# A decoder trunk step on eight cores: first weights in two parts, value copies ahead of sums, own tokens fetched behind the key/value weights

## The chip, the cores and the metric

The kernel runs on the 8 cores of one Trainium2 chip, each with its own 128 tokens of the prompt and one decode sample; the cores do not talk to each other. The metric is the device time of the slowest core, in microseconds. TensorE is called PE here, VectorE DVE, ScalarE ACT, GpSimd POOL and SyncE SP.

## The reference

One hybrid layer and a final norm, in float32, for 1024 prompt tokens and 8 decode samples:

```python
hn = rmsnorm(x, g_mix)
proj = hn @ w_in                       # q, k, v, o (512 columns each), 8 gates, u (512)
h_cell, C1, n1, m1 = mlstm_chunkwise(q, k, v, gates, C0, n0, m0)
h_m = head_rmsnorm(h_cell, g_head) * sigmoid(o)
p = (multiscale_pool(u) @ w_pool) * pool_scale
x = x + concat(h_m, p) @ w_out
h2 = rmsnorm(x, g_ffn)
x = x + (silu(h2 @ w_gate) * (h2 @ w_up)) @ w_down      # D_FF 2816
y = rmsnorm(x, g_final)
```

The state of the mLSTM at a core's first token depends on the keys, values and gates of all tokens before it.

## The kernel before

Each core works out the keys, values and gates of all 896 possible earlier tokens itself, in seven tiles of 128 ("hist" tiles 0 to 6, those that don't exist are padded), then those of its own tile. The contraction of 1024 runs over KT = 8 chunks of 128. Precision comes from splitting: `kv_hi` is the weight chunk times g_mix rounded to fp32r (ACT, function `hi`), `kv_lo` the rest (DVE, `lo`); tokens are split in the same way into `xh_mov` (ACT `hist_hi`, POOL `hist_lo`; the first two k chunks of tiles 0 and 1 apart, in `first_hi` and `first_lo`). A tile and chunk is nine matmuls: three pairs (tokens hi with kv_hi, tokens lo with kv_hi, tokens hi with kv_lo) of one with 512 columns and two with 260.

PE takes tiles 0 and 1 together, chunk by chunk, as the weights come in, so that each chunk serves two tiles. Then tiles 2 to 6 one by one. Two sets of three PSUM banks alternate; tile j may begin when ACT has copied the keys (`hist_keys`) and DVE the gates and values (`hist_gates`, `hist_values`) of tile j - 2. In between PE sums squares of the tokens over the partitions (`sum_squares`, fed by ACT `hist_square` and DVE `hist_sum`, all through one buffer `sq`), and the same for the own tokens (`own_sq` on ACT, `own_ssq` on DVE, a matmul with ones on PE, `own_std` on ACT, then `own_xn`, `hn` on DVE).

Every engine works through its own instructions in the order in which the code is written, and a wait on a semaphore holds all that stands behind it. All loads go out from SP, in the order of the code: one queue. The weights of the key/value stage are eight chunks of 516 KB (`load_chunk(0..7)`), hist tile 2 onwards share three buffers.

Behind the key/value stage come the units for q, u and o (matmuls with `hn`, plain float32, which the profile shows as two records per matmul), the state, the output projection (L1273 of the profile), the FFN with 22 gate/up pairs (L1052) and the down projection (L1326). The squares of the residual x and of the final x are summed over the partitions by matmuls with a matrix of ones, one per 128 channels (`row_squares`, L1292), into one PSUM bank. ACT then takes the root of it, for which another function table must be loaded after sigmoid.

The copy of the own values into `v_tok` (DVE) stands behind the four scalings of `v_hist` and behind `s_diag`:

```python
dve.wait_ge(kv_done, HT + 1)
dve.tensor_copy(v_tok[:, :, 0:P], ps[:, V_BANK, :]...).then_inc(ev["v_by_tok"], 1)
```

## Time and profile before

| what | value |
|---|---|
| time, median of 3 runs | 296.45 us (296.05 to 297.21) |
| the profiled execution's own time | 296.99 us |
| its span on the slowest core (core 2) | 295.3 us |
| spans of the eight cores | 292.7 to 295.3 us |
| PE busy, of the span | 280.1 us, 95% |
| DVE, ACT, POOL busy | 104.5, 63.8, 34.2 us |
| moved by DMA | 56.70 MB, mean 192 GB/s |

A timeline row of the profile has the start, the time, the engine and line, the operation and its tiles; in square brackets how long the engine had been idle and who released it. Several equal instructions stand in one row (x6). PEclk is the TensorE clock granted by the chip, 1.00 for 2.4 GHz and 0.50 for 1.2 GHz.

### The profile page before, as it was taken

Reading aid. Unit: us, or ns where it says so; the run is one execution under the profiler, and the core shown is the slowest. Engines: PE = TensorE matmul, PEld = TensorE weight load, DVE = VectorE, ACT = ScalarE, POOL = GpSimd, SP = SyncE. Lnnn points to the kernel's source line nnn. Section 1 sums busy time; section 2 is a strip of 40 time slices with the busy share of each in tenths; the row PEclk is TensorE's granted clock in tenths of the full one; section 3 lists DMA queues with packets and bytes.
Section 4 is the critical chain, followed back from the end, with each engine's and each line's share of the span. In section 5 each row is a group of like instructions: output and inputs, shape, how many; then the busy total and the mean of one; then the engine's idle time right before and its main releaser. Section 6 shows DMA issues by size and latency. Waiting matters only on the chain.

```text
span 295.3 us, 5642 instructions; the slowest of 8 cores (292.7 to 295.3 us)
## 1 busy us (share of the span) xinstructions
PE 280.1 (95%) x2155; PEld 267.0 (90%) x2155; DVE 104.5 (35%) x226; ACT 63.8 (22%) x125; POOL 34.2 (12%) x30
## 2 busy tenths in 40 slices
PE   6899699999999999999999999999999999999990
PEld 6788589999999888999999999999999999999980
DVE  0366935198431328142852142222233221000003
ACT  2666541241202201000314240000000110101012
POOL 2514351311000007101310000000000000000000
PEclk9799959999999999999999999999999999999998
DMA  6995240534120002999999999999999999500001
GB/s 166 265 324 191 71 143 2 214 127 156 49 98 0 0 2 82 217 343 313 354 333 356 138 161 331 311 328 351 331 332 329 287 341 344 210 0 2 0 2 72
DMA packets 17955, 56.70 MB, mean 192 GB/s; under 512 B 3332, under 2 KB 3592, under 8 KB 17928
## 3 DMA queue, kind: packets, MB, share of 16 engines
q1 hardware_dynamic: 17776, 55.80, 60.9%
q10 hardware_dynamic: 152, 0.53, 1.3%
q8 instruction: 18, 0.29, 0.4%
q14 instruction: 9, 0.07, 0.1%
HBM read 55.20 MB, written 1.12 MB: 191 GB/s over the span
## 4 chain that ended last, share of the span: by engine, by line
PE 88%; DMA 3%; DVE 3%; issue 2%; SPq 1%; ACT 1%; DVEq 0%; ACTq 0%
PE ps L1052 34%; PE ps L1125 29%; PE ps L1326 13%; PE ps L1273 5%; DMA ring<-w_kv 3%; PE ps L1204 2%; PE ps L1292 1%; DVE v_hist L879 1%; SPq L401 0%; PE ps L1160 0%; DVE kv_lo L708 0%; ACT L701 0%; ACT kv_hi L559 0%; PE ps L1061 0%; PE ps L1133 0%
## 5 line engine op out<-in xcount | busy, mean ns | idle before, releaser
L1125 PE MATMUL ps<-kv_hi,xh_mov 128*128 128x512 f32 x336 | 65.8, 333 | 5.0 <-DVE v_hist L744 2.8
L1125 PEld LDWEIGHTS ps<-kv_hi,xh_mov 128*128 128x128 f32 x336 | 54.3, 198 | 11.0 <-issue 5.8
L1052 PE MATMUL ps<-xn,more 128*128 128x129 f32 x448 | 50.7, 274 | 0.0
L1052 PEld LDWEIGHTS ps<-xn,more 128*128 128x128 f32 x448 | 50.3, 191 | 0.0
L1125 PE MATMUL ps<-kv_lo,xh_mov 128*128 128x512 f32 x168 | 37.1, 331 | 0.4 <-DVE kv_lo L708 0.2
L1125 PEld LDWEIGHTS ps<-kv_lo,xh_mov 128*128 128x128 f32 x168 | 28.9, 196 | 3.7 <-issue 1.1
L1052 PE MATMUL ps<-xn,ring 128*128 128x129 f32 x256 | 28.9, 274 | 0.0
L1052 PEld LDWEIGHTS ps<-xn,ring 128*128 128x128 f32 x256 | 28.7, 191 | 0.0
L1326 PE MATMUL ps<-hid,more 128*128 128x129 f32 x236 | 27.2, 274 | 0.0
L1326 PEld LDWEIGHTS ps<-hid,more 128*128 128x128 f32 x236 | 26.8, 191 | 0.0
L1028 DVE TENSOR_TENSOR gu<-ps,rstd 128x258 f32<-128x258 f32 x22 | 9.4, 427 | 45.4 <-PE ps L1052 44.9
L693 ACT ACTIVATE sig<-gu 128x129 f32<-128x129 f32 x22 | 6.9, 312 | 66.2 <-DVE gu L1028 66.2
L498 POOL TENSOR_TENSOR xh_mov<-xh_raw,xh_mov 128x1024 fp32r<-128x1024 f32 (+1 forms) x7 | 16.5, 2362 | 32.0 <-ACT xh_mov L566 32.0
L735 DVE TENSOR_REDUCE hist_ssq<-sq 128x128 f32<-128x1024 f32 x7 | 13.9, 1981 | 16.7 <-PE ps L1133 16.5
L1052 PE MATMUL ps<-hn,ring 128*128 128x129 f32 (+1 forms) x128 | 16.2, 283 | 0.5 <-DVE k_fm L889 0.5
L1052 PEld LDWEIGHTS ps<-hn,ring 128*128 128x128 f32 x128 | 15.3, 191 | 0.8 <-issue 0.8
L1037 DVE TENSOR_TENSOR x_own_sb<-ps,x_own_sb 128x129 f32<-128x129 f32 x8 | 2.3, 292 | 37.3 <-PE ps L1326 37.3
L708 DVE SCALAR_TENSOR_TENSOR kv_lo<-ring,vecs_sb,kv_hi 128x1032 fp32r<-128x1032 f32 x8 | 10.3, 1292 | 13.4 <-ACT kv_hi L559 13.3
L1273 PE MATMUL ps<-mix,more 128*128 128x129 f32 x128 | 14.6, 275 | 0.0
L1273 PEld LDWEIGHTS ps<-mix,more 128*128 128x128 f32 x128 | 14.4, 191 | 0.0
L1326 PE MATMUL ps<-hid,ring 128*128 128x129 f32 x116 | 13.4, 274 | 0.0
L1326 PEld LDWEIGHTS ps<-hid,ring 128*128 128x128 f32 x116 | 13.2, 191 | 0.0
(213 smaller groups left out, 254.4 us busy)
## 6 DMA issues: line engine op xcount, KB each, us to landing
more<-w_gu SPq DMA_DIRECT2D x28, 512.0 KB, 18.4
ring<-w_gu SPq DMA_DIRECT2D x16, 512.0 KB, 18.7
more<-w_down SPq DMA_DIRECT2D x11, 512.0 KB, 14.4
ring<-w_kv SPq DMA_DIRECT2D x8, 516.0 KB, 11.1
ring<-w_quo SPq DMA_DIRECT2D x8, 512.0 KB, 4.6
more<-w_out SPq DMA_DIRECT2D x8, 512.0 KB, 15.7
xh_raw<-x_hist SPq DMA_DIRECT2D x5, 512.0 KB, 3.3
ring<-w_down SPq DMA_DIRECT2D x5, 512.0 KB, 15.9
```

The source lines that it names most:

```text
L498: pool.tensor_tensor(xh_mov[j % 3][:, 1, ks], xh_raw[:, j % 3, ks], xh_mov[j % 3][:, 0, ks].bitcast(F32), ALU.subtract).then_inc(xh_lo, 1)
L693: act.activation(sig[:, f % 2, :], gu[:, f % 2, 0, :], ACT.Sigmoid).then_inc(sig_done, 1)
L708: dve.scalar_tensor_tensor(out=kv_lo[:, j], in0=raw_chunk(j), scalar=vec("g_mix", j), in1=kv_hi[:, j].bitcast(F32), op0=ALU.mult, op1=ALU. ...
L735: dve.tensor_reduce(hist_ssq[:, j % 2, :], sq_h.rearrange("p k t -> p t k"), AX.X, ALU.add).then_inc(xh_ssq, 1)
L879: dve.tensor_tensor(v_hist[:, j], v_hist[:, j], along(w_rel[:, j, :], P + 1), ALU.mult)\
L1028: dve.tensor_tensor(gu[:, s], ps[:, b:b + 2, 0:N], across(rstd2[:], 2), ALU.mult).then_inc(gu_norm, 1)
L1052: ins = pe.matmul(out, w[:, i, :], mov(k), start=begin and i == 0, stop=end and i == len(ks) - 1)
L1125: ins = pe.matmul(out, tokens(j, x, k), c(w[:, k]), start=first and x == 0 and w is kv_hi, stop=last and w is kv_lo)
L1204: ins = pe.matmul(nv[:, h // 2, h % 2, :], k_hist[:, j, h * P:(h + 1) * P], v_hist[:, j, h, :], start=j == 0, stop=j == HT - 1)
L1273: ins = pe.matmul(ps[:, OUT_BANK[n], 0:N], w[:, k, :], mix[:, k, :], start=begin and k == ks[0], stop=end and k == ks[-1])
L1292: return pe.matmul(ps[:, 6, 0:N], ones[:], sq2[:, n, :], start=n == 0, stop=n == KT - 1)
L1326: ins = pe.matmul(out, w[:, f - a, :], hid[:, f, :], start=f == 0, stop=f == FT - 1)
```

## The change

1. The first weight chunk is fetched in two parts (256 and 260 KB) from ACT's DMA queue, as ACT's first instructions; chunk 1 too is issued by ACT, behind its first rounding of tokens. ACT rounds the first part of chunk 0 when that has landed, and DVE takes the rest of chunk 0 in two parts. A small square root (`warm`) on ACT loads the function table at the start. PE's warm-up has 14 matmuls in place of 11. For chunk 0, PE alternates tiles 0 and 1 within each kind of pair.
2. SP fetches own tokens, gate weights, constants and hist tile 2 behind all weights.
3. On ACT and DVE the work on own tokens and gate weights moves behind the last weight chunk; DVE copies gates and values of tiles 0 and 1 ahead of the sums of squares, and in the later tiles ahead of `hist_sum` of the same turn. PE's matmul on the own squares moves from inside the pair of tiles 0 and 1 into tile 2, and the sums of hist squares (`SUMS_IN`) one tile later; tile 6 has the last two..
4. `v_tok` is copied after two of DVE's four scalings of `v_hist` (`WV_BREAK = 4`).
5. Of the eight squares, POOL adds the first seven (six additions of 128 x 129), and PE has two matmuls with ones in place of eight, for x (behind the first gate/up pair) and for y (at the end). The first gate product no longer waits for the last part of x until its eighth chunk.
6. Before the final squares, ACT does a small square root (`root`).

```diff
-        WARM_UP = 11
-        OWN_NORM_AFTER = 5
+        WARM_UP = 14
-        SUMS_IN = {2: (0,), 3: (1, 2), 4: (3,), 5: (4, 5), 6: (6,)}
+        SUMS_IN = {2: (), 3: (0, 1), 4: (2,), 5: (3, 4), 6: (5, 6)}
...
+            act.dma_start(raw_chunk(0)[:, 0:W], w_kv_d[0, :, 0:W]).then_inc(half_in, 16)
+            act.dma_start(raw_chunk(0)[:, W:KV], w_kv_d[0, :, W:KV]).then_inc(ring_in[0], 16)
+            act.wait_ge(*at("ones_set"))
+            act.activation(warm[:], eps[:], ACT.Sqrt).then_inc(ev["tables"], 1)
             first_hi(0)
+            act.dma_start(raw_chunk(1), w_kv_d[1]).then_inc(ring_in[1], 16)
             act.wait_ge(vecs_in, 16)
+            act.wait_ge(half_in, 16)
             hi(0)
...
-                if j == 2:
+                if j == 2:
+                    pe.wait_ge(*at("own_ssq"))
+                    pe.matmul(ps[:, 7, 0:E], ones[:], own_rstd[:], start=True, stop=True).then_inc(ev["own_ssq_sum"], 1)
+                elif j == 3:
                     pe.wait_ge(*at("own_std"))
...
+            def add_squares(made, total, added):
+                for n in range(1, KT - 1):
+                    pool.wait_ge(made, n + 1)
+                    if n > 1:
+                        pool.wait_ge(added, n - 1)
+                    pool.tensor_tensor(total[:], sq2[:, 0, :] if n == 1 else total[:], sq2[:, n, :], ALU.add).then_inc(added, 1)
...
-                return pe.matmul(ps[:, 6, 0:N], ones[:], sq2[:, n, :], start=n == 0, stop=n == KT - 1)
+            def sum_of_squares(total, made, added):
+                pe.wait_ge(added, KT - 2)
+                pe.matmul(ps[:, 6, 0:N], ones[:], total[:], start=True, stop=False)
+                pe.wait_ge(made, KT)
+                return pe.matmul(ps[:, 6, 0:N], ones[:], sq2[:, KT - 1, :], start=False, stop=True)
...
+                if j == WV_BREAK:
+                    dve.wait_ge(kv_done, HT + 1)
+                    dve.tensor_copy(v_tok[:, :, 0:P], ps[:, V_BANK, :].rearrange("p (h t) -> p h t", h=H))\
+                       .then_inc(ev["v_by_tok"], 1)
...
+                if n == 0:
+                    act.activation(root[:], eps[:], ACT.Sqrt).then_inc(ev["roots_loaded"], 1)
+                    act.wait_ge(x_added, KT - 2)
+                    act.wait_ge(*at("ffn_ssq"))
```

The next rows are the instructions in program order. First SP's queue from its third load on, before: `w_kv` are the weight chunks, `x_hist` with 256, 768 and 1024 columns are the first two k chunks of a tile, its other six, and a whole tile.

```order
L429 DMA ring<-w_kv 128x1032
L405 DMA xh_raw<-x_hist 128x256
L429 DMA ring<-w_kv 128x1032
L401 DMA xh_raw<-x_hist 128x768 x2
L429 DMA ring<-w_kv 128x1032
L445 DMA wg_raw<-w_g 128x64
L429 DMA ring<-w_kv 128x1032 x2
L448 DMA x_own_sb<-x_own 128x1152
L429 DMA ring<-w_kv 128x1032
L401 DMA xh_raw<-x_hist 128x1024
L451 DMA consts_sb<-consts 128x956
L429 DMA ring<-w_kv 128x1032 x2
```

The same place of the changed kernel:

```order
L411 DMA xh_raw<-x_hist 128x256
L407 DMA xh_raw<-x_hist 128x768
L435 DMA ring<-w_kv 128x1032
L407 DMA xh_raw<-x_hist 128x768
L435 DMA ring<-w_kv 128x1032 x5
L407 DMA xh_raw<-x_hist 128x1024
L452 DMA wg_raw<-w_g 128x64
L453 DMA x_own_sb<-x_own 128x1152
L454 DMA consts_sb<-consts 128x956
```

Chunks 0 and 1 have left the queue, chunk 2 now stands ahead of tile 1's second part, and everything of the own tokens stands behind the last weights.

ACT from its start, before (`kv_hi` is a rounding of weights, `xh_mov` one of tokens):

```order
L570 ACTIVATE xh_mov_90<-xh_raw 128x256
L559 ACTIVATE kv_hi<-ring,vecs_sb 128x512
L559 ACTIVATE kv_hi<-ring,vecs_sb 128x520
L570 ACTIVATE xh_mov_91<-xh_raw 128x256
L559 ACTIVATE kv_hi<-ring,vecs_sb 128x1032
L566 ACTIVATE xh_mov_90<-xh_raw 128x768
L566 ACTIVATE xh_mov_91<-xh_raw 128x768
L559 ACTIVATE kv_hi<-ring,vecs_sb 128x1032
L595 ACTIVATE wg_row<-wg_f 128x8x4
L596 ACTIVATE wg_row<-wg_f 128x8x4
L559 ACTIVATE kv_hi<-ring,vecs_sb 128x1032 x2
```

And in the changed kernel:

```order
L598 DMA ring<-w_kv 128x512
L599 DMA ring<-w_kv 128x520
L601 ACTIVATE warm<-eps 128x1
L584 ACTIVATE xh_mov_91<-xh_raw 128x256
L603 DMA ring<-w_kv 128x1032
L573 ACTIVATE kv_hi<-ring,vecs_sb 128x512
L573 ACTIVATE kv_hi<-ring,vecs_sb 128x520
L584 ACTIVATE xh_mov_92<-xh_raw 128x256
L573 ACTIVATE kv_hi<-ring,vecs_sb 128x1032
L580 ACTIVATE xh_mov_91<-xh_raw 128x768
L580 ACTIVATE xh_mov_92<-xh_raw 128x768
L573 ACTIVATE kv_hi<-ring,vecs_sb 128x1032 x6
```

The rounding of tile 1's second part (the second row with 128x768) still stands ahead of chunk 2, the gate weights no longer stand between chunks 2 and 3, and one table load is asked for by the row `warm`.

DVE from its first weights to the copies of tiles 0 and 1, before (`own_rstd` 128x144 is the sum of own squares, `hist_ssq` one of hist squares, `ghist` and `v_hist` the copies of gates and values out of PSUM):

```order
L769 TENSOR_TENSOR wg_row<-wg_f,wg_row 128x8x4
L771 TENSOR_TENSOR wg_row<-wg_f,wg_row 128x8x4
L774 TENSOR_REDUCE own_rstd<-sq 128x144
L708 SCALAR_TENSOR_TENSOR kv_lo<-ring,vecs_sb,kv_hi 128x1032 x3
L779 RECIPROCAL own_rstd<-own_rstd 128x144
L781 TENSOR_TENSOR own_f<-x_own_sb,own_rstd 128x1152
L783 TENSOR_TENSOR hn<-own_f,vecs_sb 128x1152
L735 TENSOR_REDUCE hist_ssq<-sq 128x128
L740 COPY ghist<-ps 128x8
L744 COPY v_hist<-ps 128x4x128
L740 COPY ghist<-ps 128x8
L744 COPY v_hist<-ps 128x4x128
```

The same stretch of the changed kernel:

```order
L726 SCALAR_TENSOR_TENSOR kv_lo<-ring,vecs_sb,kv_hi 128x1032 x7
L785 TENSOR_TENSOR wg_f<-wg_raw,vecs_sb 128x64
L787 TENSOR_REDUCE own_rstd<-sq 128x144
L759 COPY ghist<-ps 128x8
L763 COPY v_hist<-ps 128x4x128
L791 TENSOR_TENSOR wg_row<-wg_f,wg_row 128x8x4
L793 TENSOR_TENSOR wg_row<-wg_f,wg_row 128x8x4
L759 COPY ghist<-ps 128x8
L763 COPY v_hist<-ps 128x4x128
L754 TENSOR_REDUCE hist_ssq<-sq 128x128
L799 RECIPROCAL own_rstd<-own_rstd 128x144
L801 TENSOR_TENSOR own_f<-x_own_sb,own_rstd 128x1152
```

The copies of tile 0 now stand behind the sum of own squares alone, and the reciprocal, the two products with x and the first hist sum, which stood ahead of them, stand behind the copies of both tiles.

## Rows read from the trace of the kernel before

**Rows 1.** Every core: us from first to last instruction, mean granted clock.
```profile
core 0: 293.4 us, clock 0.980
...
core 2: 295.3 us, clock 0.978
```

**Rows 2.** The chain that ended last, core 2: start us, us, what.
```profile
4.84 10.14 DMA ring<-w_kv
...
15.06 1.17 ACT kv_hi L559
...
29.64 4.96 PE ps L1125 x30
...
36.64 0.61 DVE v_hist L744
...
37.39 8.59 PE ps L1125 x36
...
46.09 11.47 PE ps L1125 x72
...
115.69 0.44 DVE v_tok L886
...
165.78 1.56 PE ps L1292 x14
...
256.01 0.22 PE ps L1292 x2
...
288.33 1.28 ACT L701
```

**Rows 3.** Timeline of PE on core 2, first 17 us: start us, us, instruction.
```profile
1.45 4.76 PE L1137 MATMUL ps<-ones 128*128 128x128 f32 x22 [1.45 <-POOL half L491]
8.21 1.94 PE L1125 MATMUL ps<-kv_hi,xh_mov 128*128 128x512 f32 x6 [2.00 <-ACT kv_hi L559]
...
16.36 1.17 PE L1125 MATMUL ps<-kv_hi,xh_mov 128*128 128x512 f32 x6
```

**Rows 4.** DMA issues: queue, count, KB each, median us to landing.
```profile
ring<-w_kv SPq DMA_DIRECT2D x8, 516.0 KB, 11.1
...
xh_raw<-x_hist SPq DMA_DIRECT2D x2, 384.0 KB, 8.1
x_own_sb<-x_own SPq DMA_DIRECT2D x1, 576.0 KB, 13.5
```

**Rows 5.** Stretches of core 2: busy us of each engine, PEclk, DMA share, GB/s.
```profile
0.00:15.00 15.00, 11.33 (x51) 10.03 (x52) 2.59 (x2) 6.20 (x8) 6.50 (x12) 0.89 0.80 218
15.00:27.00 12.00, 11.69 (x75) 10.36 (x74) 7.92 (x8) 7.15 (x9) 2.87 (x2) 1.00 0.93 306
...
37.00:43.00 6.00, 5.61 (x19) 5.06 (x20) 2.87 (x4) 3.13 (x3) 2.32 (x2) 0.50 0.37 126
44.00:110.00 66.00, 66.00 (x415) 59.11 (x414) 29.43 (x46) 13.67 (x23) 5.96 (x3) 1.00 0.20 72
```

**Rows 6.** A stretch of core 0, same columns as rows 5.
```profile
37.40:43.00 5.60, 5.57 (x35) 5.07 (x36) 2.57 (x2) 2.79 (x3) 1.94 (x2) 1.00 0.38 115
```

**Rows 7.** Timeline of ACT on core 2, around 21 us.
```profile
21.05 1.17 ACT L601 ACTIVATE sq<-x_own_sb 128x1152 f32<-128x1152 f32 x1 [1.38 <-DMA x_own_sb<-x_own]
```

**Rows 8.** Timeline of DVE on core 2, 22 to 79 us.
```profile
22.31 2.22 DVE L774 TENSOR_REDUCE own_rstd<-sq 128x144 f32<-128x1152 f32 x1 [1.04 <-ACT sq L601]
...
34.62 1.95 DVE L735 TENSOR_REDUCE hist_ssq<-sq 128x128 f32<-128x1024 f32 x1
...
76.93 2.68 DVE L756 SCALAR_TENSOR_TENSOR s_acc<-ring,hn,s_acc 128x1032 f32<-128x1032 f32 x2
```

**Rows 9.** Timeline of PE on core 2, around 116 us.
```profile
116.61 2.02 PE L1052 MATMUL ps<-hn,ring 128*128 128x129 f32 x16 [0.55 <-DVE k_fm L889]
```

**Rows 10.** Timeline of ACT on core 2, around 166 us.
```profile
166.27 0.40 ACT L684 ACTIVATE xn<-x_own_sb,vecs_sb 128x129 f32<-128x129 f32 x1 [1.18 <-DVE x_own_sb L1019]
```

**Rows 11.** Timeline of POOL on core 2, around 122 us.
```profile
121.79 1.04 POOL L530 TENSOR_TENSOR C_s_sb<-C_s_sb,s_bc 128x512 f32<-128x512 f32 x1 [5.00 <-DVE s_bc L898]
```

More of the change, by code:

```diff
@@ L156, in trunk_program @@
     eps = place("eps", [P, 1])
+    warm = place("warm", [P, 1])
     half = place("half", [P, H])
@@ L249, in trunk_program @@
     rstd2 = place("rstd2", [P, N])
+    x_total = place("x_total", [P, N])
+    y_total = place("y_total", [P, N])
+    root = place("root", [P, 1])
     y_g = place("y_g", [P, KT, N])
@@ L292, in trunk_program @@
         ring_in = [sem(f"ring_in{i}") for i in range(NSLOT)]
+        half_in = sem("half_in")
         stored = sem("stored")
@@ L504, in _ @@
                     .then_inc(ev["first_lo"], 1)
-            for j in range(3):
+            for j in range(4):
                 hist_lo(j)
@@ L511, in _ @@
                 .then_inc(ev["own_xn_lo"], 1)
-            for j in range(3, HT):
+            for j in range(4, HT):
                 hist_lo(j)
@@ L590, in _ @@
             hist_hi(1)
-            hi(2)
+            for j in range(2, J_Q):
+                hi(j)
+            hist_hi(2)
+            act.wait_ge(x_own_in, 16)
+            act.activation(sq_own, x_own[:], ACT.Square).then_inc(ev["own_sq"], 1)
             act.wait_ge(*at("wg_scaled"))
@@ L631, in _ @@
             act.activation(gf[:, 1, :], own_rows[96:96 + H], ACT.Copy).then_inc(ev["gates_rows"], 1)
+            hist_square(5)
+            hist_square(6)
             hist_keys(5)
@@ L1101, in kv_tokens @@
             def kv_tokens(tiles, ks, begin=True, end=True):
+                terms = ((0, kv_hi), (1, kv_hi), (0, kv_lo))
                 for i, k in enumerate(ks):
-                    for j in tiles:
-                        first, last = begin and i == 0, end and i == len(ks) - 1
-                        if j < 2 and k == 0:
-                            pe.wait_ge(*at("first_hi", j + 1))
-                        elif j == HT:
-                            pe.wait_ge(*at("own_xn_lo"))
-                        elif j < 2 and k == K1 or j >= 2 and first:
-                            pe.wait_ge(xh_lo, j + 1)
-                        if j == 0 and k:
-                            pe.wait_ge(w_hi, k + 2)
-                        if first and j >= 2:
-                            pe.wait_ge(k_evac, min(j, HT) - 1)
-                            pe.wait_ge(v_evac, min(j, HT) - 1)
-                        for x, w in ((0, kv_hi), (1, kv_hi), (0, kv_lo)):
-                            if j < 2 and k == 0 and x:
-                                pe.wait_ge(*at("first_lo", j + 1))
-                            if j == 0 and w is kv_lo:
-                                pe.wait_ge(w_lo, k + 1)
-                            for part, (out, c) in enumerate(kv_parts(j)):
-                                if j == 0 and k == 0 and not x and w is kv_hi and part < 2:
-                                    pe.wait_ge(w_hi, part + 1)
-                                ins = pe.matmul(out, tokens(j, x, k), c(w[:, k]),
-                                                start=first and x == 0 and w is kv_hi, stop=last and w is kv_lo)
-                        if last:
@@ new lines, in kv_tokens @@
+                    first, last = begin and i == 0, end and i == len(ks) - 1
+                    if tiles == (0, 1) and k == 0:
+                        order = [(j, x, w) for x, w in terms for j in tiles]
+                    else:
+                        order = [(j, x, w) for j in tiles for x, w in terms]
+                    for j, x, w in order:
+                        head = x == 0 and w is kv_hi
+                        if head:
+                            if j < 2 and k == 0:
+                                pe.wait_ge(*at("first_hi", j + 1))
+                            elif j == HT:
+                                pe.wait_ge(*at("own_xn_lo"))
+                            elif j < 2 and k == K1 or j >= 2 and first:
+                                pe.wait_ge(xh_lo, j + 1)
+                            if j == 0 and k:
+                                pe.wait_ge(w_hi, k + 2)
+                            if first and j >= 2:
+                                pe.wait_ge(k_evac, min(j, HT) - 1)
+                                pe.wait_ge(v_evac, min(j, HT) - 1)
+                        if j < 2 and k == 0 and x:
+                            pe.wait_ge(*at("first_lo", j + 1))
+                        if j == 0 and k and w is kv_lo:
+                            pe.wait_ge(w_lo, k + 2)
+                        for part, (out, c) in enumerate(kv_parts(j)):
+                            if j == 0 and k == 0 and not x and part < 2:
+                                pe.wait_ge(w_lo if w is kv_lo else w_hi, part + 1)
+                            ins = pe.matmul(out, tokens(j, x, k), c(w[:, k]), start=first and head, stop=last and w is kv_lo)
+                        if last and w is kv_lo:
@@ L1137, in _ @@
                 pe.matmul(ps[:, 7, 0:P], ones[:], ones[:], start=True, stop=True)
-            kv_tokens((0, 1), range(0, OWN_NORM_AFTER), end=False)
-            pe.wait_ge(*at("own_ssq"))
-            pe.matmul(ps[:, 7, 0:E], ones[:], own_rstd[:], start=True, stop=True).then_inc(ev["own_ssq_sum"], 1)
-            kv_tokens((0, 1), range(OWN_NORM_AFTER, KT), begin=False)
+            kv_tokens((0, 1), range(KT))
             for j in range(2, HT):
```

143 lines of the change are left out of this document (69 added, 74 removed).

## The prediction

> **What bounds the kernel now.** I read the cores first: the slowest, core 2, spans 295.3 us and the best of those shown 293.4, with almost the same mean clock [rows 1]. Then the chain of waits: nearly all of it is PE, so what counts is where PE isn't at full rate. A stretch from 44 to 110 us shows PE busy for all 66.0 us at clock 1.00, while DVE works for 29.4 and ACT for 13.7 of them [rows 5]; there nothing but less PE work could help. The losses lie elsewhere, and the reader is to see five. (a) The start: PE's first real matmul is at 8.21 after 2.00 us of idleness, and six take 1.94 where six later take 1.17 [rows 3]. (b) Chunk 2: its weights land 10.14 us after 4.84, at 14.98, ACT begins at 15.06, PE at 16.36 [rows 2, 3]. From there the pair of tiles 0 and 1 runs to 29.64 + 4.96 = 34.60 [rows 2]. (c) The border to tile 2: PE is idle from 34.60 until 37.39, since the copy of the values (36.64) stood behind a sum that only began at 34.62 [rows 2, 8]; and the clock then stands at 0.50 for 37 to 43 us [rows 5]. The first 36 matmuls of tile 2 take 8.59 us where 72 take 11.47, so 36 should take 5.74: 2.85 us are lost [rows 2]. Core 0 kept 1.00 in the same stretch and lost nothing of this kind [rows 6]. (d) 0.55 us before 116.61 [rows 9]. (e) The sums of squares and the end: sixteen PE records of ones for x, as many for y, and a table load of 1.28 us at 288.33 with everything waiting [rows 2].
>
> **The change, part by part.** All sums are made against the profiled execution, 296.99 us, which lies 0.54 above the median of 296.45.
>
> *The first weights.* Chunk 0 leaves earlier and in two parts, on a second queue. But chunk 2 can't start before ACT has rounded tile 1's second part, which now stands behind chunk 2 in SP's queue. What must have landed is the same as before: chunks 0 to 2 (3 x 516 KB), both tiles with all eight k chunks (2 x 512) and the vectors (53), 2.63 MB [rows 4]. The engines for DMA were 0.80 busy in the first 15 us, at a mean of 218 GB/s [rows 5], so I give the last of these the same landing time, 14.98. Behind it ACT must still round 128x768, about 0.75 of the 1.17 us of a chunk, 0.87, and then the chunk itself; from ACT's start on a chunk to PE's start on it took 16.36 - 15.06 = 1.30 [rows 2, 3]. PE starts chunk 2 at 14.98 + 0.87 + 1.30 = 17.15, which is 0.8 later than before. Whatever chunk 0 gains (PE's longer warm-up, 14 instead of 11 matmuls at 4.76 / 11 = 0.43 each, ends at 1.45 + 6.06 = 7.5, 0.7 before the old start) is lost in waiting there. The split, the early table load and the earlier issue are therefore worth nothing in the sum; the bounds are 1.2 us of gain, if the earlier issue brings all landings forward by the 1 us or so that chunk 0 leaves sooner, and 1 us of loss, if chunk 1, issued later than before and in turn with the other queue, becomes the late one.
>
> *The rest of the pair.* Six chunks of 18 matmuls are 108 x 11.47 / 72 = 17.2 us. Before they took 34.60 - 16.36 = 18.2, the last us in small waits for chunks 2, 6 and 7. In the changed order own tokens, constants and hist tile 2, 1.57 MB, no longer compete: at the 306 GB/s of the second stretch [rows 5] the last chunk lands some 5 us sooner, and a chunk comes every 1.7 us where PE needs 2.87. So PE is the bound: 17.15 + 17.2 = 34.35 at full clock.
>
> *The clock.* PE still waits for weights before chunk 1 or 2, idle for one to three microseconds in all. Before, an idle time of 2.00 us and one of 2.79 us went with half-rate matmuls behind them on core 2, while core 0 crossed the same border without any [rows 2, 3, 5, 6]. The price is thus between 0 and 2.85 us; since the slowest of eight cores counts I take the middle, 1.4. The pair ends at 35.75, 1.15 later than before.
>
> *The border.* Will the copies be in time? Own tokens are now nearly last; all 6.8 MB had landed by about 27 us before. Then come ACT's square 1.17 [rows 7], DVE's sum 2.22 [rows 8], and tile 0's values 0.61 [rows 2]: 31.0. But tile 0 is finished 1.43 before the pair, at 34.3, so the copy waits for PE and is done at about 35.1, before PE asks at 35.75. The keys' copy stands behind `hist_square` on ACT, which waits for the same sum, and is ready too. The idle 2.79 goes. With it goes the reason for the half clock behind it, 2.85. Tile 2's first half is then over at 35.75 + 5.74, plus the own-square matmul of two records moved here (0.2), at 41.7, where it was 37.39 + 8.59 = 45.98 before: **4.3 us gained**.
>
> *Tiles 3 to 6.* Everything behind the copies is now late in its tile: own tokens' norm, hist tile 3 and so on. SP's load of tile 3 waits for the first square, ACT's rounding of tile 4 for the own tokens' (their chain ends some 10 us after the pair), POOL's lower half of tile 3 now stands ahead of the own tokens'. I followed each to the tile that needs it, and all have over 3 us left, because ACT and DVE are mostly idle in this stretch [rows 5]. One hasn't: in tile 6 PE wants two sums after 36 matmuls, 5.74. When tile 5 ends DVE does the copies of gates and values (0.61 for the values, about 0.75 for both), a sum of 1.95 [rows 8], a sample product of 1.34 (half of the 2.68 row) and the last sum of 1.95: 6.0. **0.3 us lost**. Bounds: 0 and 1.
>
> *The value copy.* DVE's work ahead of `k_fm` is the same, only the order changes, so PE's unit starts at once: **0.5 gained** [rows 9]. Its next wait, for `k_fm`, comes two microseconds later, when that is done.
>
> *Squares of x.* 14 records took 1.56 [rows 2], two more 0.22; four remain, 0.45: **1.3 gained**, if two things hold. The last part of x is scaled at 166.27 + 0.40 = 166.67 [rows 10]; PE now gets to it after seven k chunks, 14 records or 1.6 us behind 165.78, at 167.3: in time. POOL's six additions of 128x129 have no row; the nearest is 1.04 us for 128x512 [rows 11]. From below 0.2 each, from above 1.04 each; even so they end about 1.5 us behind the last square that they need, and PE asks only 32 records later, at 165.78 + 3.6 = 169.4. Hidden.
>
> *Squares of y.* Seven pairs of records at 0.22 leave the down projection [rows 2], and POOL's total is multiplied while PE waits for the last square: **1.5 gained**. The function table is loaded behind the last sigmoid, with over 3 us before the first final x: **1.3 gained** [rows 2]. In the first 40 us no table was loaded between copies, squares and the first root, so the squares won't throw it out again.
>
> For this table the Trainium skill (ScalarE: Activation LUTs, What ACT_TABLE_LOAD costs) gives another price: a switch of sets costs a drain of about 1.38 us besides the load. By the page the end would give back 2.7 us and not 1.3. The row speaks against it: the chain goes from the load at 288.33 + 1.28 on to the root at once.
>
> Sum: 4.3 - 0.3 + 0.5 + 1.3 + 1.5 + 1.3 = 8.6. 296.99 - 8.6 = 288.4; less 0.54, **287.9 us** against the median of 296.45.
>
> **The rivals.** *A smooth start* (22%): the first transfers land up to a microsecond sooner and the clock doesn't fall on any core. For it: PE's gap before its first weights closes. Against: 2.63 MB have to come. 1.4 to 2.6 better: 286.0.
>
> *A rough start* (15%): chunk 1, issued by ACT behind its first rounding, is late, PE idles before chunk 1 and again before 2, and the half clock takes its full 2.85 price. For it: chunk 1's issue now stands behind a wait for tokens and their rounding. 1.45 + 1 worse: 290.3. The Trainium skill (DMA: Bandwidth & Descriptors, Issuing engines are not separate DMA queues) says that loads from two engines share the same 16 DMA engines and a second issuer saves only issuing time; by that rule this rival is likelier than the smooth start, and the trace's DMA share of 0.80 [rows 5] fits it.
>
> *The border stall stays* (6%): values of tile 0 stand behind own tokens fetched last. If these land later than 31 us on one core, PE waits again, and the 2.85 may come back. 2.8 + 2.85 less what lateness leaves: 292.5. Against it: 4 us of room.
>
> *A drain goes too* (3%): the load's removal at the end is worth more than its row, through a drain unseen there. As a mechanism of this kernel it would be bounded by the table load's own size again, 1.3: 286.6.
>
> *Slower than before* (3%): the half clock isn't left again in the pair. 8.6 us of gain are used up when over 17 us more are spent at half rate; all eight chunks at half rate cost 144 x 0.159 = 23 us, 302 us. Its deciding point is 17 us of half clock; the longest stretch seen is 6 [rows 5]. *No change* (3%): stall and rough start together.
>
> **How the numbers follow.** The forecast case has 48%, by itself 286.8 to 289.3. Faster cases are 48 + 22 + 15 + 6 + 3 = 94%, the change of under 0.5% (about what a measurement of this kernel can tell from none) 3%, slower 3%. The range leaves out the stall, the no-change and slower cases and the tips of the others: 285.2 to 291.0.
>
> **What would show it.** In the changed profile: PE starts chunk 2 at 16.5 to 17.5; the pair ends at 34.3 to 37; no idle before tile 2 and clock 1.00 in its first half; at most 0.5 us of idleness in tile 6; none before the second q unit; four ones-records behind the first gate/up pair; at the end no table load. I am wrong if chunk 2 starts well before 16, if own tokens land after 31, or if POOL's additions hold PE.

## The result, and the profile after

The changed kernel takes 292.28 to 292.92 us in the executions that count, against 296.46 (median) for the kernel before beside it: a ratio of 0.9865, 95% interval 0.9837 to 0.9894. That is 4.0 us faster, where 8.6 had been forecast, and 292.5 lies above the range. (Two further executions, in which one die ran at a lower clock, are left out.)

The cores of the changed kernel (span, mean granted clock); core 6 is now the slowest:

```profile
core 2: 289.4 us, clock 0.983
...
core 6: 290.7 us, clock 0.986
```

All eight lie between 289.4 and 290.7. The chain that ended last, on core 6 (start us, us, what), answers to [rows 2]. The lines have moved: L1125 is L1159 now, L1052 is L1080, L1292 is L1325 and L1327, L1326 is L1363, and the root of the end, L701, is L718.

```profile
1.07 4.67 DMA xh_raw<-x_hist
...
5.84 9.92 DMA ring<-w_kv
...
15.84 1.16 ACT kv_hi L573
17.01 0.14 issue
17.14 28.38 PE ps L1159 x162
45.52 0.24 PE ps L1177 x2
45.76 11.29 PE ps L1159 x72
...
116.41 1.79 PE ps L1080 x16
...
165.34 1.56 PE ps L1080 x14
166.91 0.22 PE ps L1344 x2
...
168.92 0.22 PE ps L1325 x2
169.14 0.22 PE ps L1327 x2
...
244.41 39.33 PE ps L1363 x352
...
285.24 0.38 ACT rstd L718
```

Read it from the end. From the second half of tile 2 (45.76) to the end of the span it is 290.7 - 45.76 = 244.9 us; before it was 295.3 - 46.09 = 249.2 [rows 2]. Those 4.3 us are nearly all of the 4.6 by which the span is shorter. Up to there the changed kernel has gained 0.3 us, and 4.3 had been forecast. The reason is the third row: a weight chunk that is 9.92 us on its way from 5.84, and it isn't chunk 2 but chunk 1. ACT's timeline shows whose issue it is (`ACTq`), SP's what had been issued by then, and PE's what it costs:

```profile
5.84 0.34 ACTq L603 DMA_DIRECT2D ring<-w_kv  x1
...
15.84 1.16 ACT L573 ACTIVATE kv_hi<-ring,vecs_sb 128x1032 fp32r<-128x1032 f32 x1 [6.91 <-DMA ring<-w_kv]
...
26.39 1.17 ACT L615 ACTIVATE sq<-x_own_sb 128x1152 f32<-128x1152 f32 x1 [0.51 <-DMA x_own_sb<-x_own]
```

```profile
2.93 0.43 SPq L435 DMA_DIRECT2D ring<-w_kv  x1
3.41 0.63 SPq L407 DMA_DIRECT2D xh_raw<-x_hist  x1
4.08 4.12 SPq L435 DMA_DIRECT2D ring<-w_kv  x5
```

```profile
7.44 1.10 PE L1159 MATMUL ps<-kv_hi,xh_mov 128*128 128x512 f32 x3 [0.47 <-ACT kv_hi L573]
...
10.58 1.11 PE L1159 MATMUL ps<-kv_lo,xh_mov 128*128 128x512 f32 x6
17.14 2.06 PE L1159 MATMUL ps<-kv_hi,xh_mov 128*128 128x512 f32 x6 [5.45 <-ACT kv_hi L573]
...
22.44 1.38 PE L1159 MATMUL ps<-kv_hi,xh_mov 128*128 128x512 f32 x6
```

PE takes up chunk 0 at 7.44, 0.8 sooner than before [rows 3], is through with it at 11.7, and then idles for 5.45 us. Chunk 1 starts at 17.14, at half rate (six in 2.06 instead of 1.10), and chunk 2 only at 22.44, where 17.15 had been forecast. The stretches of core 6 (columns as in [rows 5]) show the clock at its lower level, 0.50, for the six microseconds behind the idle time, and then 1.00 throughout, across the border to tile 2 as well, where it had been 0.50 before [rows 5]:

```profile
7.00:12.00 5.00, 3.56 (x18) 2.68 (x18) 1.42 (x2) 1.33 (x3) 0.86 (x2) 1.00 0.98 264
12.00:17.00 5.00, 0.00 (x0) 0.00 (x0) 0.00 (x0) 1.16 (x2) 0.00 (x0) 0.92 0.95 339
17.00:23.00 6.00, 5.86 (x20) 5.21 (x21) 4.67 (x3) 6.00 (x7) 5.00 (x2) 0.50 0.99 317
...
34.50:37.50 3.00, 3.00 (x21) 2.75 (x20) 0.00 (x0) 0.00 (x0) 0.00 (x0) 1.00 0.55 175
37.50:46.00 8.50, 8.50 (x56) 7.71 (x55) 3.74 (x7) 2.14 (x3) 2.57 (x2) 1.00 0.01 2
```

PE has nothing to do from 12 to 17 us while the DMA engines are 0.95 busy and move 339 GB/s: they work, but on something else first. All cores show it: chunk 1 is rounded at 14.6 to 15.8, and PE idles for 4.3 to 5.5 us ahead of it.

The packets of the two queues on core 6 show where the 9.92 us go. `q1` is SP's queue and `q10` ACT's (packets, MB, share of the 16 engines' time), first from 7 to 10 us, then from 10 to 15.8:

```profile
q1 hardware_dynamic: 253, 0.76, 98.4%
```

```profile
q1 hardware_dynamic: 385, 1.32, 66.4%
q10 hardware_dynamic: 144, 0.53, 28.5%
```

For the first 4.25 us behind its issue nothing of chunk 1 moves; its first packet starts at 10.09 (what ACT's queue moves between 5.84 and 7 us is still chunk 0). From there to its last packet, at 15.22, it has a third of the bytes. On the eight cores the first packet starts 4.1 to 5.0 us behind the issue.

The stall in tile 6 is there too, 0.50 us where 0.3 was forecast (PE's timeline):

```profile
93.63 0.35 PE L1166 MATMUL ps<-ones,hist_ssq 128*128 128x1 f32 x2 [0.50 <-DVE hist_ssq L754]
```

### The profile page after: what moved, and what is told of

Its sections match the earlier page's. It is cut to its first block, busy times and chain, and to the rows that moved or that the text cites. A ratio compares the mean times of both kernels' runs of the same rounds, so it can differ in the third digit from the quotient of the medians.

```text
span 290.7 us, 5637 instructions; the slowest of 8 cores (289.4 to 290.7 us)
## 1 busy us (share of the span) xinstructions
PE 275.9 (95%) x2137; PEld 263.8 (91%) x2137; DVE 106.7 (37%) x227; ACT 63.7 (22%) x127; POOL 39.5 (14%) x42
## 4 chain that ended last, share of the span: by engine, by line
PE 90%; DMA 5%; DVE 3%; ACT 1%; issue 1%; DVEq 0%; ACTq 0%
PE ps L1080 35%; PE ps L1159 29%; PE ps L1363 14%; PE ps L1306 5%; DMA ring<-w_kv 3%; PE ps L1237 2%; DMA xh_raw<-x_hist 2%; DVE hist_ssq L754 1%; PE ps L1193 0%; DVE s_acc L775 0%; ACT kv_hi L573 0%; PE ps L1166 0%; PE ps L1089 0%; DVE rstd L1067 0%; PE ps L1295 0%
## 5 line engine op out<-in xcount | busy, mean ns | idle before, releaser
L1159 PE MATMUL ps<-kv_hi,xh_mov 128*128 128x512 f32 x336 | 64.7, 329 | 6.6 <-ACT kv_hi L573 5.9
L1159 PEld LDWEIGHTS ps<-kv_hi,xh_mov 128*128 128x128 f32 x336 | 53.5, 194 | 12.5 <-issue 7.4
L1080 PE MATMUL ps<-xn,more 128*128 128x129 f32 x446 | 50.6, 274 | 0.0
L1080 PEld LDWEIGHTS ps<-xn,more 128*128 128x128 f32 x446 | 50.2, 191 | 0.0
L1159 PE MATMUL ps<-kv_lo,xh_mov 128*128 128x512 f32 x168 | 36.2, 326 | 0.0
L1159 PEld LDWEIGHTS ps<-kv_lo,xh_mov 128*128 128x128 f32 x168 | 28.5, 193 | 2.6
L1080 PE MATMUL ps<-xn,ring 128*128 128x129 f32 x256 | 28.9, 274 | 0.0
L1080 PEld LDWEIGHTS ps<-xn,ring 128*128 128x128 f32 x256 | 28.8, 191 | 0.0
L1363 PE MATMUL ps<-hid,more 128*128 128x129 f32 x236 | 26.7, 274 | 0.0
L1363 PEld LDWEIGHTS ps<-hid,more 128*128 128x128 f32 x236 | 26.5, 191 | 0.0
L499 POOL TENSOR_TENSOR xh_mov<-xh_raw,xh_mov 128x1024 fp32r<-128x1024 f32 (+1 forms) x7 | 18.2, 2601 | 34.1 <-ACT xh_mov L580 34.1
L726 DVE SCALAR_TENSOR_TENSOR kv_lo<-ring,vecs_sb,kv_hi 128x1032 fp32r<-128x1032 f32 (+2 forms) x9 | 14.0, 1612 | 16.9 <-ACT kv_hi L573 16.9
L1080 PE MATMUL ps<-hn,ring 128*128 128x129 f32 (+1 forms) x128 | 16.1, 283 | 0.0
L1080 PEld LDWEIGHTS ps<-hn,ring 128*128 128x128 f32 x128 | 15.4, 191 | 0.0
L1306 PE MATMUL ps<-mix,more 128*128 128x129 f32 x128 | 14.6, 275 | 0.0
L1363 PE MATMUL ps<-hid,ring 128*128 128x129 f32 x116 | 13.1, 274 | 0.0
L1363 PEld LDWEIGHTS ps<-hid,ring 128*128 128x128 f32 x116 | 13.0, 191 | 0.0
```

What stands on the lines that cost most here:

```text
L499: pool.tensor_tensor(xh_mov[j % 3][:, 1, ks], xh_raw[:, j % 3, ks], xh_mov[j % 3][:, 0, ks].bitcast(F32), ALU.subtract).then_inc(xh_lo, 1)
L726: dve.scalar_tensor_tensor(out=kv_lo[:, j, cols_], in0=raw_chunk(j)[:, cols_], scalar=vec("g_mix", j), in1=kv_hi[:, j, cols_].bitcast(F32) ...
L1080: ins = pe.matmul(out, w[:, i, :], mov(k), start=begin and i == 0, stop=end and i == len(ks) - 1)
L1159: ins = pe.matmul(out, tokens(j, x, k), c(w[:, k]), start=first and head, stop=last and w is kv_lo)
L1306: ins = pe.matmul(ps[:, OUT_BANK[n], 0:N], w[:, k, :], mix[:, k, :], start=begin and k == ks[0], stop=end and k == ks[-1])
L1363: ins = pe.matmul(out, w[:, f - a, :], hid[:, f, :], start=f == 0, stop=f == FT - 1)
```

## Experiments

Three theories were to be told apart: that chunk 1 is late since it is issued late, behind and beside SP's fetches (the late issue); that ACT's own DMA queue is slow or gets a small share whenever it is used (the slow queue); and that an earlier start is given back further on. Letters in the expectations mean what the same expectation spells out. To compare the starts of all kernels I use one mark, the first of the eight matmuls of the own gates in the middle of tile 4, as a mean over the eight cores. It stands at 67.98 us before and at 67.50 in the changed kernel.

The first eight kernels ran on a chip that grants TensorE less clock from about 130 us on, whatever the kernel (last section); there the kernel before takes 310.0 and 310.4 us. The last four ran on another, where it takes 297.06.

The mark lies ahead of the late fall, but three of the profiles on the first of these chips show a clock of 0.81 ahead of the mark too, for 6.5 to 15.2 us between 22 and 43 us: in *Chunk 1 issued by ACT at once* on two cores, in *The kernel before with the value copy, the squares and the root alone* and in *The changed kernel again* on six each. In such a stretch (core 4 of the last of these) 18 matmuls take 3.19 us, where they take 2.87 at 1.00:

```profile
28.32 1.24 PE L1159 MATMUL ps<-kv_hi,xh_mov 128*128 128x512 f32 x6
...
31.51 1.23 PE L1159 MATMUL ps<-kv_hi,xh_mov 128*128 128x512 f32 x6
```

A tenth of the length of these stretches puts the mean mark of the last two profiles late by about 1.0 us, an estimate, and that of the first by under 0.2.

### Chunk 1 issued by SP

```diff
-            act.dma_start(raw_chunk(1), w_kv_d[1]).then_inc(ring_in[1], 16)
...
             load_first(1)
+            load_chunk(1)
             load_hist(0)
             load_chunk(2)
```

> The changed kernel, but chunk 1 of the key/value weights is issued by SP behind the first tokens of tile 1, as in the kernel before; chunk 0 stays on ACT's queue in two parts. Theory A (chunk 1 came last because it went out on the second queue, behind a first queue full of other loads): it lands at about 9 to 10 us instead of 15 to 16, PE's idle of 4.3 to 5.5 us before it goes, chunk 2 is started at about 17, the pair of tiles ends at 34 to 36, and the time is near the forecast, 287 to 289 us. Theory B (the key/value weights are bounded by the total of bytes, whoever issues them): chunk 1 or 2 lands at about 15 in any case, the pair ends at 38 or later and the time stays within 1 us of the changed kernel's 292.5.

305.14 and 306.20 us, against 310.02 before. Chunk 1 is rounded at 9.7 to 10.7 us and the long idle time is gone; the mark comes at 65.66. What remains is a wait ahead of chunk 2, 1.5 to 2.9 us on seven of the cores. That the total of bytes holds chunk 1 back, whoever issues it, is refuted. The expected times, 287 to 289 us, lie 3.5 to 5.5 under the changed kernel's 292.5; on this chip, where that one takes 308.48, this run and the next two come out 2.3 to 3.3 under it, so the gain is smaller than expected.

### Chunk 1 issued by ACT at once

```diff
             act.dma_start(raw_chunk(0)[:, W:KV], w_kv_d[0, :, W:KV]).then_inc(ring_in[0], 16)
+            act.dma_start(raw_chunk(1), w_kv_d[1]).then_inc(ring_in[1], 16)
...
             first_hi(0)
-            act.dma_start(raw_chunk(1), w_kv_d[1]).then_inc(ring_in[1], 16)
```

> The changed kernel, but ACT issues chunk 1 right behind the two parts of chunk 0, at about 2 us instead of 4.0 to 5.8. Theory A1 (what delays chunk 1 is the small share of the second queue beside a full first one): it still takes some 8 to 10 us, lands at 11 to 13, and about half of the loss comes back, 289.5 to 291.5 us. Theory A2 (what delays it is the late issue, behind ACT's wait for the first tokens): it lands at 9 to 10 as before, and the time is as with chunk 1 on SP, 287 to 289 us.

305.28 us, ratio 0.9834 (0.9797 to 0.987). Chunk 1 is rounded at 10.3 to 11.2, the mark comes at 64.65. It is the same queue as in the changed kernel, and only the moment of issue differs (1.99 instead of 4.0 to 5.8 us): that speaks for the late issue. But the transfer still took 8.3 to 9.2 us, which is what the slow queue (A1) was expected to show, and it landed between the two expectations, so this run alone doesn't rule out the slow queue.

### Chunks 0 and 1 issued by SP

```diff
-            act.dma_start(...)      # both halves of chunk 0, and chunk 1
...
             sp.dma_start(vecs[:], vecs_d).then_inc(vecs_in, 16)
+            sp.dma_start(raw_chunk(0)[:, 0:W], w_kv_d[0, :, 0:W]).then_inc(half_in, 16)
+            sp.dma_start(raw_chunk(0)[:, W:KV], w_kv_d[0, :, W:KV]).then_inc(ring_in[0], 16)
             load_first(1)
+            load_chunk(1)
             load_hist(0)
```

> The changed kernel, but SP issues both parts of chunk 0 and chunk 1, in the order of the kernel before; nothing of the first weights is on ACT's queue. Theory A: the same pair end and time as with chunk 1 alone on SP, within 0.7 us, 287 to 289 us; the first tokens land at 3.3 to 3.8 us again on every core, where they landed at 4.0 to 5.8 beside ACT's loads. Rival: the second queue for chunk 0 is worth something by itself; then this is slower than with chunk 1 alone on SP by 0.7 us or more.

305.78 us, ratio 0.9849 (0.9812 to 0.9886). Chunk 1 is rounded at 10.0 to 12.0, the mark comes at 65.27. One queue does nearly as well as two.

### The kernel before with the value copy, the squares and the root alone

```diff
+                if j == 4:
+                    dve.wait_ge(kv_done, HT + 1)
+                    dve.tensor_copy(v_tok[:, :, 0:P], ps[:, V_BANK, :]...).then_inc(ev["v_by_tok"], 1)
...
+            add_squares(x_sq, x_total, x_added)
+            add_squares(y_sq, y_total, y_added)
...
+                    act.activation(root[:], eps[:], ACT.Sqrt).then_inc(ev["roots_loaded"], 1)
```

> The kernel before with only the later parts of the change: the value copy after two of the four scalings, the squares of x and y added on POOL with two matmuls each, the first gate product split, the function table loaded before the final squares. Everything up to the own tile is the kernel before. By the forecast's terms 0.5 + 1.3 + 1.5 + 1.3 = 4.6 us are gained: 291.9 us against 296.45. Rival: the gain of the changed kernel came from its start, and these parts are partly hidden or held up by POOL; then this one gains under 3 us.

306.38 us, ratio 0.9869 (0.9829 to 0.9908): 4.0 us gained. These terms were forecast at 4.6, and bring alone about as much as the entire change did on the other chips (0.9865 and 0.9867). The start and the border are those of before, and PE waits 0.6 to 2.8 us for the values of tile 0; on core 6:

```profile
39.18 1.17 PE L1146 MATMUL ps<-kv_hi,xh_mov 128*128 128x512 f32 x6 [2.19 <-DVE v_hist L764]
```

### The changed kernel again

> The changed kernel itself, as a control beside the next three. Theory A (chunk 1, issued by ScalarE only behind the first tokens, comes late, and this eats the gain of the start): a ratio to before of about 0.987 as the first time, chunk 1 converted from 14.6 to 15.8 us on all cores, TensorE idle 4.3 to 5.5 us ahead of it, the gate matmuls between tiles 4 and 5 (the first of the 8) at 67.5 us on the mean of the cores against 68.0 before. Rival: the lateness was an accident of the one profile, then chunk 1 is converted by 12 us on some cores and the ratio is below 0.98.

308.48 us, ratio 0.9938 (0.9916 to 0.996) on the throttled chip; 0.987 was expected, so that number missed. The start is nearly the one expected: chunk 1 rounded at 14.3 to 16.1, idle 2.7 to 6.0 ahead of it, the mark at 68.12, of which about 1.0 is the clock of 0.81. On this chip it is slower than the kernel with the other edits alone (ratios 0.9938 and 0.9869): by these times the new start together with the new border costs about 2 us here, where 4 had been forecast to be gained. Their marks, 68.12 and 67.70, both with about 1.0 of the clock of 0.81, show only 0.4 of the 2; the rest isn't located.

### Chunk 1 at once, and tile 5's sum ahead of its copies

```diff
-            hist_gates(5)
-            hist_values(5)
             hist_sum(5)
-            sample_product(7)
+            hist_gates(5)
+            hist_values(5)
             hist_sum(6)
+            sample_product(7)
```

Besides the edit of *Chunk 1 issued by ACT at once*.

> The changed kernel with chunk 1 issued by ScalarE right behind the halves of chunk 0, and with VectorE's sum of squares of tile 5 ahead of that tile's gates and values instead of behind them (the last sum, tile 6's, ahead of the last product). Theory A: chunk 1 converted from about 10.3 to 11.2 us, the first gate matmul at about 64.7 on the mean of the cores, 2.9 earlier than in the changed kernel, and the 0.50 us idle ahead of the sum in tile 6 gone: 3.3 us under the changed kernel where the clock isn't throttled late, ratio about 0.975. Rival B (the start's gain is given back behind tile 2 whatever starts it): within 1 us of the changed kernel, although the gate matmuls come earlier.

305.15 us, ratio 0.982 (0.9782 to 0.9858), 3.3 under the changed kernel, as expected; the mark comes at 64.54, 3.6 us sooner, of which about 1.0 is the clock of 0.81 that this profile doesn't have. Chunk 1 is rounded at 8.9 to 11.9, somewhat wider than expected. From the mark to the first matmul of the down projection the changed kernel needs 188.9 us here and this one 188.1 (means over the cores): the gain isn't given back.

### SP waits for chunk 1

```diff
             load_hist(0)
+            sp.wait_ge(ring_in[1], 16)
             load_chunk(2)
```

> The changed kernel, where SyncE issues chunk 2 and all that follows only once chunk 1 has landed; chunk 1 is issued by ScalarE where it is in the changed kernel, behind the first tokens. If chunk 1 is late because SyncE's queue is full beside it (A1), it lands by about 10.5 us (4.0 to 5.8 us of issue and some 5 us), and what follows is late instead. If it is late whatever else is in flight, as the queue that ScalarE issues on is slow by itself (A2), it lands at 14 to 16 us as in the changed kernel, and the start gets worse by what chunk 2 comes later. In both the time is the changed kernel's or up to 4 us more.

308.29 us, ratio 0.9924 (0.9894 to 0.9954). ACT issues chunk 1 at 3.97 to 5.56 us, as late as in the changed kernel, but it is rounded at 9.9 to 11.6. ACT's timeline on core 7, then the list of DMA issues (tiles, queue, KB each, median us to landing) of that core:

```profile
5.11 0.33 ACTq L604 DMA_DIRECT2D ring<-w_kv  x1
...
10.22 1.16 ACT L574 ACTIVATE kv_hi<-ring,vecs_sb 128x1032 fp32r<-128x1032 f32 x1 [2.01 <-DMA ring<-w_kv]
```

```profile
ring<-w_kv ACTq DMA_DIRECT2D x1, 516.0 KB, 5.0
```

5.0 us, where the same transfer took 9.92 in the changed kernel. On the eight cores it takes 4.8 to 6.8 us here, and 9.0 to 10.9 in the changed kernel. So the slow queue falls: it is the fetches issued ahead of chunk 1 and beside it that make it late. What was held back is late now: PE waits 2 to 5 us for chunk 2, and the mark comes at 67.29.

### The kernel before, with chunk 1 issued late by ACT

```diff
-            load_chunk(1)
...
             first_hi(0)
+            act.dma_start(raw_chunk(1), w_kv_d[1]).then_inc(ring_in[1], 16)
```

> The kernel before with one edit: chunk 1 is issued by ScalarE behind the conversion of the first tokens instead of by SyncE. Theory A: chunk 1 converted at 14 to 16 us instead of about 11, TensorE idle 3 to 5 us ahead of it, and the half clock behind the idle time; the wait of 2.3 to 2.8 us at the border to tile 2 takes up part of it, so 1 to 3 us slower than before. Rival: chunk 1 doesn't come late without the halves and the reordered fetches, and the time is within 0.5 us of before.

311.86 us, ratio 1.0039 (1.0019 to 1.0059): 1.2 us slower, by this one edit. Chunk 1 is rounded at 12.3 to 14.6 (before: 9.3 to 11.0; expected were 14 to 16), and PE idles 0.5 to 2.0 us ahead of it instead of 3 to 5. PE's timeline on core 5:

```profile
15.87 1.19 PE L1125 MATMUL ps<-kv_hi,xh_mov 128*128 128x512 f32 x6 [2.02 <-ACT kv_hi L558]
...
39.43 0.94 PE L1125 MATMUL ps<-kv_hi,xh_mov 128*128 128x512 f32 x4 [1.12 <-DVE v_hist L744]
```

The wait at the border has shrunk to 1.1 us on every core (before 2.3 to 2.8 over the cores, 2.79 on core 2 by [rows 2]). The clock, too, stays at 1.00 there (26 to 42 us) on every core, where it had fallen on core 2 before [rows 5]. The mark stands at 67.82, no later than the 67.98 of before on another chip. Against the 67.70 of the other edits alone, whose start is that of before, it is 0.1 later, or about 1.1, an estimate, without the clock of 0.81 in that profile, which would be the 1.2 us of the total. So the shorter wait and the kept clock hide at least part of the late chunk's price. In the changed kernel, which removes that wait, nothing hides it.

### Chunk 2 issued by ACT too

```diff
+            act.dma_start(raw_chunk(2), w_kv_d[2]).then_inc(ring_in[2], 16)
...
-            load_chunk(2)
```

This and the next two have tile 5's sum early.

> As the version with chunk 1 at once and tile 5's sum early, but chunk 2 too is issued by ScalarE, behind chunk 1, and not by SyncE. If the start is held by how SyncE's and ScalarE's queues share the transfers, chunk 2 lands earlier, by up to 1.5 us, the wait of 0.5 to 2.5 us ahead of it goes, and the time falls by up to 1.5 us. If it is held by all the bytes that chunk 2's products need (three chunks and most of two tiles of tokens, about 2.6 MB at 260 to 330 GB/s), nothing changes beyond 0.5 us.

290.57 us (0.9796, 0.976 to 0.9832), 1.5 us *slower* than the version without this edit on the same chip (289.02, below). Neither expectation held: the mark moved from 63.86 to 64.85. Chunk 2 is rounded at 15.5 on the mean instead of 14.9. Three chunks behind one another on ACT's queue don't share the engines better.

### The first weights as before

```diff
-            act.dma_start(...)      # both halves of chunk 0, and chunk 1
...
             sp.dma_start(vecs[:], vecs_d).then_inc(vecs_in, 16)
+            sp.dma_start(...)       # both halves of chunk 0
             load_first(1)
+            load_chunk(1)
             load_hist(0)
-            load_chunk(2)
             load_hist(1)
+            load_chunk(2)
```

> The changed kernel with tile 5's sum early, but with SyncE issuing everything in the order of before up to chunk 2 (first tokens, vectors, chunk 0 in two halves behind each other, second first tokens, chunk 1, the rest of tiles 0 and 1, chunk 2), and chunks 3 to 7, the own tokens, constants and gate weights as in the change. So it tells what the split start on two queues is worth over the old one. Theory: next to nothing, within 0.7 us of the version with chunk 1 at once; the gain of the start is that of the border to tile 2. Rival: the second queue brings 1 us and more.

288.68 and 289.36 us, ratio 0.9744 (0.9707 to 0.978), the mark at 63.87. With SP issuing in the old order the kernel is as fast as with chunk 1 at once on ACT. The second queue is worth nothing that can be measured here; what the mark gains on the kernel before, 4.1 us, comes from what the change does behind these fetches: the border to tile 2 and the small waits of the pair.

### Chunk 1 at once, again, and the changed kernel, again

> The version with chunk 1 at once and tile 5's sum early once more, on the same chip as the other three of this call, to compare them with: 3.3 us under the changed kernel, 5 to 8 us under the kernel before, more where the clock isn't throttled late in the kernel.

> The changed kernel, on the same chip as the other three of this call: 3.3 us over the version with chunk 1 at once and tile 5's sum early; against before 0.987 where the clock isn't throttled late in the kernel, 0.994 where it is.

No new edit: the version of *Chunk 1 at once, and tile 5's sum ahead of its copies* and the changed kernel. 289.02 us (0.9746, 0.9718 to 0.9774) and 293.04 us (0.9867, 0.9841 to 0.9893) on the same chip: 4.0 us apart, with the marks at 63.86 and 67.68, 3.8 apart. Here nothing is throttled late, and this version beats both kernels, 8.0 us under the one before. The chain of its slowest core, 6:

```profile
3.63 11.36 DMA xh_raw<-x_hist
15.11 0.71 issue
15.82 1.15 ACT kv_hi L573
17.06 1.92 DVE kv_lo L726
...
19.12 22.78 PE ps L1159 x138
41.90 0.24 PE ps L1177 x2
42.15 11.29 PE ps L1159 x72
```

And PE on that core at chunk 2:

```profile
17.11 1.67 PE L1159 MATMUL ps<-kv_hi,xh_mov 128*128 128x512 f32 x6 [1.88 <-ACT kv_hi L573]
19.12 1.20 PE L1159 MATMUL ps<-kv_lo,xh_mov 128*128 128x512 f32 x3 [0.34 <-DVE kv_lo L726]
```

With chunk 1 in time, chunk 2 starts at 17.11, after tile 1's second part landed at 15.0 and was rounded; the forecast, by that same path, was 17.15. That is the slowest core; on the others chunk 2 is rounded 0.7 to 1.6 us sooner. Tile 2's first half is over at 41.90 (forecast 41.7 with the own-square matmul, here before it), and on the mean of the cores at 40.5.

| kernel | chunk 1 rounded at | mark, us | time, us | ratio to before |
|---|---|---|---|---|
| before (profile) | 9.3 to 11.0 | 67.98 | 296.46 | 1 |
| changed (first profile) | 14.6 to 15.8 | 67.50 | 292.5 | 0.9865 |
| changed, throttled chip | 14.3 to 16.1 | 68.12 | 308.48 | 0.9938 |
| other edits alone, throttled | 9.3 to 11.2 | 67.70 | 306.38 | 0.9869 |
| chunk 1 at once + sum, throttled | 8.9 to 11.9 | 64.54 | 305.15 | 0.982 |
| changed, last chip | 15.0 to 15.8 | 67.68 | 293.04 | 0.9867 |
| chunk 1 at once + sum, last chip | 8.6 to 10.7 | 63.86 | 289.02 | 0.9746 |

## Why the prediction was wrong

The step that failed is **the first weights**, where the split and the earlier issue were costed at nothing and chunk 2 was to start at 17.15. It asked when the last of the 2.63 MB would land, and took it for granted that chunk 1 would be in by then. Chunk 1, 516 KB of that sum, was itself the last: its issue had moved from early in SP's queue to a place behind ACT's wait for the first tokens (4.0 to 5.8 us), when SP had already issued six to eight transfers, chunk 2 and the rest of tiles 0 and 1 among them. It landed at 15.76 on core 6, only 0.8 us behind the 14.98 that the forecast gave to the last item; but the last item was one that PE needs a whole chunk of work earlier. So PE first worked off chunk 1, 18 matmuls that need 2.87 us at full clock, in 22.44 - 17.14 = 5.3, most of it at half clock. Chunk 2 so began 5.3 us late against the forecast. As no half clock was left to pay behind it, the 1.4 us set aside for it there fell away: the pair ended at about 39.7 instead of 35.75, 4.0 us late. Of the 4.5 us between the profiled execution's 292.92 and the forecast 288.4 that is 4.0; the other 0.5 lies outside the span (292.92 - 290.7 = 2.2, before 1.7).

The late chunk stood in the text twice: as the lower bound of the first weights, a loss of 1 us, and as the rival of a rough start at 290.3, with 15%. The mechanism was named, but its price was too small, 1 us as a bound and 2.45 as a rival: I had put down a little more idleness, and not worked out when the chunk would land. What it costs is the difference of the changed kernel to the version with chunk 1 at once, 4.0 us, less the 0.5 to 0.8 that tile 5's early sum brings: 3.2 to 3.5. Without that sum the version with chunk 1 at once would take about 289.5 to 289.8, an estimate, which is inside the range but 1.6 to 1.9 above the forecast 287.9; so the late chunk is the main part of the miss and not all of it. On the mean of the cores the terms behind the start give 0.6 less than forecast (below), and 0.5 lies outside the span.

The Trainium skill was quoted there (DMA: Bandwidth & Descriptors, Issuing engines are not separate DMA queues): a second issuer saves only issuing time. The runs agree, as the old order on SP's one queue reaches 0.9744 and chunk 1 at once on the second queue 0.9746. I had used the rule only to weigh two rivals, and still took the move to the second queue as harmless in the sum.

Point by point:

- *The rest of the pair*, 17.2 us for six chunks at full clock: right, 39.7 - 22.44 = 17.3.
- *The border*, idle 2.79 and half clock 2.85 gone: right. Own tokens were squared at 26.39, and no idle time stands at the border, at clock 1.00. But the late chunk took back as much: 22.44 - 16.36 = 6.1 us later at chunk 2, against 5.6 gained at the border and about 0.9 of small waits within the pair.
- With chunk 1 in time the forecast of the start holds: chunk 2 at 17.11, tile 2's first half over at 41.9 on the slowest core, the mark 67.98 - 63.86 = 4.1 us sooner, with 4.3 forecast.
- *Tile 6*, 0.3 lost: 0.50. With tile 5's sum ahead of its copies the wait is gone, and from the matmul on the own squares to the end takes 245.1 instead of 245.9 us (means over the cores).
- *The value copy*, 0.5, *the squares of x and y*, 1.3 and 1.5, *the table load*, 1.3: together 4.6. The kernel with these alone gained 4.0 with an interval from 2.9 to 5.3. In the trace the second q unit has no wait at 116.41, four records of ones stand behind the first gate/up pair, and the root at 285.24 follows the last sum directly. From the mark to the first matmul of the down projection it is 175.5 us instead of 176.8 on every core, 1.3 less, which is 0.5 + 1.3 - 0.5; the rest to the end takes 47.1 instead of 49.6 (means over the cores), 2.5 less where 2.8 were forecast.
- *POOL's additions*, between 0.2 and 1.04 each, hidden: right. The last of six for y, on POOL's timeline:

```profile
279.82 0.41 POOL L560 TENSOR_TENSOR y_total<-y_total,sq 128x129 f32<-128x129 f32 x1 [4.50 <-ACT sq L715]
```

- *The drain*: by the Trainium skill (ScalarE: Activation LUTs, What ACT_TABLE_LOAD costs) the end would have given back 1.38 us more. No run shows it: squares of y and load together brought 2.5, less than the rows' 2.8. In the changed profile a sigmoid runs from 245.09 for 0.31 us, the load from 245.43 for 1.28 and `root` from 246.72, with no gap on either side of the load.

## What to carry to other kernels

A transfer that is moved to another engine's queue must be costed by when it is issued and by what all queues have issued before then, not by how early its engine comes to it: here it waited over 4 us for its first packet, and PE with it, while the DMA engines were fully busy. Work out the landing time of every item that the next step needs, not of the sum alone. And a wait that a change removes further on may have been hiding other lateness, so that price and gain must be added up in order of time.

## What the runs showed of the hardware

Of two queues that both had work, the one that was late got its turn late. With SP's chunks and tokens issued before it, ACT's 516 KB took 9.92 us on core 6, 53 GB/s of the 264 to 339 GB/s that the core moved meanwhile; issued at 1.99 us it took 8.3 to 9.2, and with SP held back 4.8 to 6.8. In the changed kernel its first packet started 4.1 to 5.0 us behind its issue, where that of chunk 0 on the same queue started 1.2 to 1.6 us behind its own; from its first packet to its last, chunk 1 had 28 to 42% of the bytes moved. Issued at 1.99 us, still behind chunk 0 on its queue, it waited 3.1 to 4.1 us and then had 44 to 57%.

The Trainium skill (DMA: Bandwidth & Descriptors, Queues, rings and completion order) says that a DMA engine takes turns between the queue rows that have work, packet by packet. By turns of equal size chunk 1 would have got about half and landed some 4 us behind its issue, at about 10 us, an estimate; the trace shows 15.76. The packets show both parts of the difference: on core 6 4.25 us without any packet of chunk 1, and then a third of the bytes and not half. What held the first packet back, and why the share stayed at a third, isn't shown.

On one chip TensorE's granted clock falls to 0.81 again and again from 129 to 137 us on, in all eight profiles taken there. These are the rows of the clock (40 slices of the span, tenths of full speed) of the changed kernel on that chip and on the last one; the 8 in the fifth slice of the first is the early stretch of 0.81:

```profile
PEclk9979899999999999998898898898898898899997
```

```profile
PEclk9969999999999999999999999999999999999998
```

From the mark to the first matmul of the down projection the changed kernel takes 175.5 us and the kernel before 176.8 at clock 1.00. The five profiles on that chip with the changed kernel's code in between took 188.7 to 189.7 us, 13 to 14 more, at a mean clock of 0.91 to 0.93. Why the changed kernel stands so much nearer to the one before on that chip (0.9938 against 0.9865 and 0.9867) stays open, as no trace of the kernel before was taken there.
